# Feed-forward weight slabs: the low part is made by an adding DMA instead of a GpSimd subtraction

**Trace summary.** How to read it: one execution, slowest core, us unless ns; L and a number is a source line. 1 busy time by engine, 2 the same in 40 slices (tenths; PEclk the granted TensorE clock), 3 DMA queues, 4 the chain that set the end, 5 groups by cost and what they waited for, 6 DMA issues and landing times.

```text
span 674.9 us, 9472 instructions
## 1 busy us (share of the span) xinstructions
PE 668.8 (99%) x3238; PEld 553.7 (82%) x3238; DVE 504.8 (75%) x701; ACT 370.2 (55%) x662; POOL 322.9 (48%) x194
## 2 busy tenths in 40 slices
PE   9999999999999999999999999999999999999998
PEld 7878787788888888888888888888888888888886
DVE  6667898555555555785559879788797888978897
ACT  7467676676665566543347546254463525536360
POOL 0246676456556653444446436246352454435532
PEclk9999999999999999999999999999999999999999
DMA  8222242222232213555222232414132151220303
GB/s 320 95 93 94 76 128 82 78 81 93 96 94 75 71 45 113 157 181 188 82 93 93 100 118 65 153 62 154 64 113 104 62 186 62 93 101 25 125 0 125
DMA packets 22909, 69.87 MB, mean 104 GB/s; under 512 B 2731, under 2 KB 4011, under 8 KB 22876
## 3 DMA queue, kind: packets, MB, share of 16 engines
q1 hardware_dynamic: 22588, 68.92, 30.3%
q10 hardware_dynamic: 288, 0.52, 0.2%
HBM read 67.27 MB, written 2.16 MB: 103 GB/s over the span
## 4 chain that ended last, share of the span: by engine, by line
PE 94%; DVE 2%; ACT 2%; issue 1%; DMA 1%; POOL 0%; SPq 0%; DVEq 0%; ACTq 0%
PE bank L1375 20%; PE bank L1377 20%; PE bank L1376 20%; PE bank L1692 8%; PE bank L1689 8%; PE bank L1691 8%; PE bank L1476 3%; PE bank L1538 2%; PE bank L1525 2%; PE bank L1559 1%; PE bank L1561 1%; DMA store<-x_t 1%; PE bank L1661 1%; DVE store L1010 0%; PE bank L1404 0%
## 5 line engine op out<-in xcount | busy, mean ns | idle before, releaser
L534 POOL TENSOR_TENSOR w_lo<-w_raw,w_hi 128x1024 fp32r<-128x1024 f32 x77 | 190.2, 2474 | 232.7 <-ACT w_hi L624 232.7
L1375 PE MATMUL bank<-qk_hi,w_hi 128*128 128x512 f32 x320 | 125.0, 391 | 0.0
L1377 PE MATMUL bank<-qk_hi,w_lo 128*128 128x512 f32 x320 | 124.5, 389 | 0.0
L1376 PE MATMUL bank<-qk_lo,w_hi 128*128 128x512 f32 x320 | 124.5, 389 | 0.0
L1375 PE MATMUL bank<-x_hi,w_hi 128*128 128x512 f32 x304 | 122.4, 403 | 1.6 <-DVE v_parts L1016 1.1
L1377 PE MATMUL bank<-x_hi,w_lo 128*128 128x512 f32 x304 | 118.8, 391 | 0.0
L1376 PE MATMUL bank<-x_lo,w_hi 128*128 128x512 f32 x304 | 118.4, 389 | 0.0
L624 ACT ACTIVATE w_hi<-w_raw 128x1024 fp32r<-128x1024 f32 x80 | 83.9, 1056 | 59.4 <-PE bank L1377 55.0
L1258 DVE SCALAR_TENSOR_TENSOR store<-bank,softmax,store 128x512 f32<-128x512 f32 x101 | 72.0, 744 | 23.2 <-PE bank L1692 23.1
L1692 PE MATMUL bank<-v_parts,x_lo 128*128 128x512 f32 (+1 forms) x218 | 84.4, 387 | 0.0
L1689 PE MATMUL bank<-v_parts,x_hi 128*128 128x512 f32 (+1 forms) x218 | 84.4, 387 | 0.0
(11 more groups left out here) (165 smaller groups left out, 1213.1 us busy)
## 6 DMA issues: line engine op xcount, KB each, us to landing
w_raw<-slabs SPq DMA_DIRECT2D x80, 512.0 KB, 3.3
bias_m<-slabs SPq DMA_DIRECT2D x16, 512.0 KB, 3.6
qk_hi_again<-slabs SPq DMA_DIRECT2D x16, 512.0 KB, 5.2
store<-x_t SPq DMA_DIRECT2D x16, 256.0 KB, 3.4
bias_m<-tab_dram SPq DMA_DIRECT2D x8, 256.0 KB, 4.3
out<-store SPq DMA_DIRECT2D x7, 256.0 KB, 2.1
bias_m<-tab_dram SPq DMA_DIRECT2D x8, 128.0 KB, 3.6
w_raw<-slabs ACTq DMA_DIRECT2D x2, 256.0 KB, 3.4
```

The lines of the kernel that those rows point to most:

```text
L534: pool.tensor_tensor(w_lo[:, g % WS, :], w_raw[:, g % RAW, :], w_hi[:, g % WS, :].bitcast(F32), ALU.subtract).then_inc(w_lo_ready, 1)
L1375: pe.matmul(out_, wh, xh, start=first, stop=False)
L1376: pe.matmul(out_, wh, xl, start=False, stop=False)
L1377: last = pe.matmul(out_, wl, xh, start=False, stop=end)
```

**Starting point.**

- measured time, median of 3: 677.76 us
- span of the profiled execution: 674.9 us
- TensorE matmul busy: 668.8 us, 99%
- VectorE busy: 504.8 us, 75%
- ScalarE busy: 370.2 us, 55%
- GpSimd busy: 322.9 us, 48%
- low parts of weight slabs on GpSimd: 77, 2474 ns each, 190.2 us
- rounding of weight slabs on ScalarE: 80, 1056 ns each, 83.9 us

**Reference program.**

```python
x = x + merged @ w_out[l]
h2 = rms_norm(x, g_ffn[l])
x = x + jnp.square(jax.nn.relu(h2 @ w_ff1[l])) @ w_ff2[l]   # 1024 -> 4096 -> 1024
```

**Modification.** For slabs 3 to 6 of every chunk ScalarE writes the negated rounded slab into `w_lo`, by a second pass over the raw slab with scale -1, and GpSimd issues a DMA from `w_raw` to `w_lo` that adds. The matmuls of those slabs and the reloads of their raw slots wait for the DMA's own semaphore, one for each slot of `w_lo`. The first chunk of TensorE's loop, and all of GpSimd's, are written out.

```diff
@@ -51,6 +51,7 @@
 LATE = G_BRANCH + 2
 AHEAD = 7
 RAW, WS = 4, 2
+CHUNK_SLOTS = TILES // WS
 FIRST = 4
 WARM_UP = 10
 
@@ -215,6 +216,8 @@
         const_ready, ident_ready = sem("const_ready"), sem("ident_ready")
         par_ready = sem("par_ready")
         w_hi_ready, w_lo_ready = sem("w_hi_ready"), sem("w_lo_ready")
+        w_minus_ready = sem("w_minus_ready")
+        w_lo_added = [sem(f"w_lo_added{i}") for i in range(WS)]
         slab_done = sem("slab_done")
         acc_read = sem("acc_read")
         x_hi_ready, x_lo_ready = sem("x_hi_ready"), sem("x_lo_ready")
@@ -257,6 +260,10 @@
         rest_sum_ready, half_done = sem("rest_sum_ready"), sem("half_done")
         out_ready = sem("out_ready")
 
+        def lo_added(j, c):
+
+            return 16 * (CHUNK_SLOTS * c + (j - 1) // WS)
+
         def qk_count(slab):
 
             return sum(kind in "qk" for kind in QKV_KIND[:slab])
@@ -420,6 +427,8 @@
                     if g < RAW + 2:
                         sp.wait_ge(first_ready, g - RAW + 1)
                         sp.wait_ge(rest_ready, g - RAW + 1)
+                    elif g - RAW > G_FF + WS:
+                        sp.wait_ge(w_lo_added[(g - RAW) % WS], lo_added(g - RAW - G_FF, 0))
                     else:
                         sp.wait_ge(w_lo_ready, g - RAW)
                 sp.dma_start(w_raw[:, g % RAW, :], slabs[g]).then_inc(arrived[g % RAW], 16)
@@ -483,7 +492,7 @@
             def load_up(j, c):
 
                 src = slab_of(c, G_FF + j)
-                sp.wait_ge(w_lo_ready, c * TILES + (G_FF + j - RAW))
+                sp.wait_ge(w_lo_added[(G_FF + j - RAW) % WS], lo_added(j - RAW, c))
                 sp.dma_start(w_raw[:, (G_FF + j) % RAW, :], src).then_inc(arrived[(G_FF + j) % RAW], 16)
 
             def reload(b, done, count, c):
@@ -579,7 +588,10 @@
 
             def up_lo(j, c):
 
-                split_lo(G_FF + j, c * TILES + (G_FF + j + 3))
+                g = G_FF + j
+                pool.wait_ge(w_minus_ready, c * TILES + (j - 2))
+                pool.dma_start(w_lo[:, g % WS, :].bitcast(F32), w_raw[:, g % RAW, :],
+                               accum_op=ALU.add).then_inc(w_lo_added[g % WS], 16)
 
             def down_lo(k, c):
 
@@ -609,7 +621,7 @@
                 pool.wait_ge(u_lo_ready, u_count(3, c))
                 down_lo(5, c)
 
-            with pool.Fori(0, CHUNKS - 1) as c:
+            for c in range(CHUNKS - 1):
                 chunk_lows(c)
             last_lows(CHUNKS - 1)
 
@@ -843,6 +855,12 @@
                     act.wait_ge(u_ready, c * TILES + (3 if k == 0 else 4))
                 act.activation(halves(x_hi[:, k, :]), u_from[k], ACT.Copy).then_inc(u_hi_ready, 1)
 
+            def split_minus(j, c):
+
+                g = G_FF + j
+                act.activation(w_lo[:, g % WS, :], w_raw[:, g % RAW, :], ACT.Copy,
+                               scale=-1.0).then_inc(w_minus_ready, 1)
+
             def mean_squares(t):
 
                 act.activation(flat(store[:, 2 * t:2 * t + 2, :]), x1_rows[:, t, :], ACT.Square,
...
@@ -855,6 +873,7 @@
                 down_hi(2, c)
                 relu(1, c)
                 split_hi(G_FF + 3, c)
+                split_minus(3, c)
                 square(1, c)
                 if first:
                     act.wait_ge(x1_rows_ready, KT)
@@ -1675,7 +1698,10 @@
             def up(j, c):
 
                 g = G_FF + j
-                pe.wait_ge(w_lo_ready, c * TILES + g)
+                if isinstance(c, int) and c == 0 and j <= WS:
+                    pe.wait_ge(w_lo_ready, g)
+                else:
+                    pe.wait_ge(w_lo_added[g % WS], lo_added(j, c))
                 if j >= 2:
                     pe.wait_ge(relu_ready, c * TILES + (j - 1))
                 slab_part(g, bank[7 - j % 2], from_qk, range(KT)).then_inc(slab_done, 1)
@@ -1723,11 +1749,16 @@
                 last = slab_part(G_FF, bank[7], from_qk, [kt], kt == 0, kt == KT - 1)
             last.then_inc(slab_done, 1)
             x1_transpose(N_OUT - 1)
-            with pe.Fori(0, CHUNKS - 2) as c:
+            def chunk(c):
+
                 for j in range(1, TILES + 1):
                     up(j, c)
                 for k in range(PRODUCTS):
                     product(k, c)
+
+            chunk(0)
+            with pe.Fori(1, CHUNKS - 2) as c:
+                chunk(c)
             b, c = CHUNKS - 2, CHUNKS - 1
             for j in range(1, TILES + 1):
                 up(j, b)
```

More of the change, by code:

```diff
@@ L865, in chunk @@
                 split_hi(G_FF + 4, c)
+                split_minus(4, c)
                 square(2, c)
@@ L876, in chunk @@
                 split_hi(G_FF + 5, c)
+                split_minus(5, c)
                 split_hi(G_FF + 6, c)
+                split_minus(6, c)
                 down_hi(4, c)
```

**Outcome.** Slower: a run takes 3.9% more time than it did.

The changed kernel takes 703.87 us (median of 4 runs, 702.57 to 704.84) beside 677.45 us for the kernel before (4 runs, 676.58 to 677.97). The ratio is 1.0389, with a 95% interval of 1.0371 to 1.0406. The spans of the two profiled executions are 703.0 and 674.9 us, 28.1 us apart.

The account below looks back on a forecast made before the run. The prediction took TensorE to bound the kernel where the change acts. Eight chunks times 3 us of stall, 24 us, on top of 677.5 us gave 701 us, with a range of 688 to 723 us.

Parts of the forecast that it names:

- VectorE, ScalarE and GpSimd all had room: In the feed-forward chunk, all three engines were said to have room, while TensorE ran with no idle time.
- a freed GpSimd gives nothing: Feed-forward part: taking 2.4 us subtractions off GpSimd removes nothing from the path that sets the end.
- the DMA has 2.5 us from the end of the negated pass before TensorE stalls: Third slab of a chunk: negated half there at about 481.3, first weight load at 483.86, leaving the DMA 2.5 us.
- the adding DMA takes 5 to 6 us: From GpSimd's issue to landing, the adding DMA was estimated at 5 to 6 us; a plain 512 KB load takes 3.3.
- the two reasons given: For the adding DMA's 5 to 6 us: it must read its destination, and GpSimd makes its descriptors.
- Stalls of 2.5 to 3.5 us, 24 us over eight chunks: TensorE stalls about 2.5 to 3.5 us before the third slab; eight chunks times 3 us are 24 us.
- the 3 us a chunk: Stall before the third slab as put into the forecast: 3 us in each of eight chunks.
- slab 4 is as late by itself but hidden behind slab 3's stall: The fourth slab gets nearly the same later deadline as the third, and so costs little more.
- slabs 5 and 6 hide under the products: The fifth and sixth slabs of a chunk are made under the seven products and hide.
- the added ScalarE work with them: The added ScalarE passes, about 1 us each, were said to lie in slack.
- The sum: Eight chunks times 3 us of stall before the third slab, 24 us, added to the time before.
- 701 us: Predicted time of the whole changed kernel, range 688 to 723 us; chance 0.94 for slower by over 0.2%.

**Why the prediction came close, and which terms were off.**

The main cause of the 26.4 us is that the low part of the third slab of each chunk is made by a path some 2.2 us too long. In the kernel before, TensorE asked for it 0.36 us after GpSimd had finished a 3.04 us subtraction. With the change it takes a second ScalarE pass of 1 us, 0.3 us to the issue, and a DMA of 4.5 us that adds, and TensorE stands idle 2.2 us in each of eight chunks, 17.4 us by the trace. Behind five of these eight stalls TensorE then ran 8 or 9 matmuls at half its clock, which cost another 8.3 us. With slabs 3 and 4 of each chunk put back to the subtraction, and all other adding DMAs kept, the kernel took 676.6 us beside 677.41 for the kernel before.

- **That VectorE, ScalarE and GpSimd all had room: not so for VectorE.** In the kernel before it was busy for all 5.60 us of the stretch in which the third slab is split. No wait of TensorE in the changed kernel hung on it: the 16.9 us of idle time before the slabs' matmuls are all put down to the adding DMA.
- **That a freed GpSimd gives nothing: right.** Its busy time fell from 322.9 to 264.8 us and no part of that came back. TensorE was never waiting for GpSimd's load, only for the moment of each low part.
- **That the DMA has 2.5 us from the end of the negated pass before TensorE stalls: right but for 0.2 us.** The 2.5 us were counted to the slab's first weight load (483.86 us in the trace before); its first matmul starts at 484.08. From the end of the pass to the matmul the changed kernel took 0.29 + 4.51 + 0.12 = 4.92 us, so 2.2 us too long; 2.18 was measured.
- **That the adding DMA takes 5 to 6 us, reasoned from a plain load's 3.3 us and the need to read the destination: too long for the slab that counts.** It took 4.5 us before slab 3, and 5.2 us in the median. Of the two reasons given, that it reads its destination and adds holds: as a plain copy the same DMA took 2.9 us and the kernel 683.74 us, so adding is worth 1.6 us a time and, with the clock that then stays up, 20.1 us in all. That GpSimd issues it showed no cost of its own: the copy's 2.9 us lie below the 3.3 us of the plain loads, though those come from HBM.
- **Stalls of 2.5 to 3.5 us, 24 us over eight chunks: mis-sized.** They were 2.2 us each, 17.4 us. Of the 3 us a chunk, 1 us was the DMA's length put too high (5.5 for 4.5) and 0.2 the deadline; the 0.4 us of hand-offs to and from the DMA, left out, went the other way.
- **That slab 4 is as late by itself but hidden behind slab 3's stall: right.** It added 1.1 us, in two chunks. With slab 3 alone put back to the subtraction, the gap moved to slab 4, 2.35 to 2.49 us in seven chunks, and the kernel still took 701.28 us.
- **That slabs 5 and 6 hide under the products, and the added ScalarE work with them: right**, by the 676.6 us above. But the ScalarE pass of slab 3 is part of the path: with the negated half written before the rounding and not after it, the kernel took 693.17 us.
- **Left out: the clock.** The sum counted the wait and took the matmuls behind it to run as before. Behind five of the eight stalls TensorE ran at its 1.2 GHz level for 8 or 9 matmuls (0.43 us apart and not 0.23), 8.3 us in all. So it is luck that 701 us lies this near to 703.87: stalls put 6.6 us too high and half-pace matmuls left out at 8.3 us cancel.

**What to carry to other kernels.**

When a product is moved from an engine with room to a DMA, compare the time from trigger to landing with the slack in front of the consumer, not the busy times: here a GpSimd subtraction of 3.04 us became 5.9 us of pass and DMA where 0.4 us was to spare. Look for the tightest of the places that the helper serves; the other 14 of these DMAs were free. When a busy engine is going to stand idle for some microseconds, price the clock behind the gap as well as the gap, and expect two late producers in a row to cost little more than one where the stall for the first also moves the deadline of the second: here the fourth slab's DMA alone cost 23.9 us, and with the third's it was 26.4.

**What the runs showed of the hardware that was not expected.**

- **The clock fell behind idle times of 2.2 us.** After 2.1 to 2.3 us without a matmul the granted clock went down to half, at the restart or up to 1.5 us behind it, in five of eight cases with the change and in six of seven with only slab 3 put back to the subtraction. After idle times of 0.5 to 1.3 us (the negated half written first, 15 gaps) it did so in none, nor after the one idle time of 1.9 us with the plain copy. Gaps of the same length differed in this; what decides between them was not found out. With only slab 3 subtracted the fastest of four runs (697.29 us) had a mean granted clock of 0.993 and the slowest (703.79) one of 0.985.
- **An addition makes an SBUF-to-SBUF DMA of 512 KB 1.6 us longer** (4.5 us beside 2.9) and doubles the engines' time for the same packets, 11.6% of the span beside 5.6%. GpSimd's own part grows too, from 0.56 to 0.87 us at the issue in the mean.
- **The adding DMA of slab 4 took 5.2 us and that of slab 3 took 4.5.** The reload of slab 3's raw slot is issued when slab 3's DMA lands, and so runs beside slab 4's DMA. With the change all seven of slab 4's DMAs had such a load beside them and took 5.20 to 5.25 us (one 6.45). With slab 3 subtracted, which frees the slot earlier, none of the seven had one, and they took 4.50 to 4.65 us. No run moved the reload alone.
- **A GpSimd subtraction and VectorE work can slow each other down.** In the kernel before, one VectorE operation of each chunk (128x1024, 1.22 us in the changed kernel) took 3.43 us in the median while GpSimd subtracted the third slab, and that subtraction took 3.04 us where the fourth slab's took 2.40. With the subtractions of slabs 3 and 4 put back it took 3.42 us again in six of seven chunks. At least part of VectorE's 34 us less of busy time comes from there.
